# First x and k/v weights in four pairs of smaller pieces, with one more product of zeros ahead

## The diff under test

The first loads are cut into four pairs with two steps of k each (2 KB in each partition) in place of two pairs with four; each piece has a semaphore of its own, and the loop over the products waits four times in place of two. The order of the products and the total of bytes stay. One product of zeros is added ahead.

```diff
-        x_in = [sem(f"x_in{c}") for c in range(2)]
-        kv_in = [sem(f"kv_in{c}") for c in range(2)]
+        x_in = [sem(f"x_in{c}") for c in range(4)]
+        kv_in = [sem(f"kv_in{c}") for c in range(4)]
...
-            for c in range(2):
-                ks = slice(4 * c, 4 * c + 4)
+            for c in range(4):
+                ks = slice(2 * c, 2 * c + 2)
                 sp.dma_start(feat[:, ks, :], x_t[:, ks, :]).then_inc(x_in[c], 16)
                 sp.dma_start(slot("kv", k=KD)[:, ks, :], w_in[KV0 // 256, :, ks, :]).then_inc(kv_in[c], 16)
...
             pe.wait_ge(zeros_set, 1)
-            keep_busy(bank[0], 11)
+            keep_busy(bank[0], 12)
             pe.wait_ge(consts, 4)
...
-            for c in range(2):
+            for c in range(4):
                 pe.wait_ge(x_in[c], 16)
                 pe.wait_ge(kv_in[c], 16)
-                for k in range(4 * c, 4 * c + 4):
+                for k in (2 * c, 2 * c + 1):
```

## What the kernel has to compute

```python
def hybrid_mixer(x, w_in, b_in, sinks, w_o_attn, w_pool_mix, pool_scale, w_o_pool, w_out):
    proj = x @ w_in + b_in
    q, k, v, u, g_attn, g_pool = jnp.split(proj, SPLITS, axis=-1)
    ...
    y_attn = sliding_window_sink_attention(q, k, v, sinks) @ w_o_attn
    y_pool = multiscale_pool(u, w_pool_mix, pool_scale) @ w_o_pool
    merged = jax.nn.sigmoid(g_attn) * y_attn + jax.nn.sigmoid(g_pool) * y_pool
    return merged @ w_out

def reference(...):
    h = hybrid_mixer(x, ...)
    x = layer_norm(DEEPNORM_ALPHA * x + h, ln1_g[l], ln1_b[l])
    h = topk_moe(x, ...)   # act = (up + 1) * (gate * sigmoid(1.702 * gate)); act @ w_down[e]
    x = layer_norm(DEEPNORM_ALPHA * x + h, ln2_g[l], ln2_b[l])
```

## The kernel as it stood

| | |
|---|---|
| median of the runs | 1121.19 us |
| profiled execution: time, span | 1123.48 us, 1121.7 us |
| TensorE busy | 1068.2 us (95%) |
| DMA, whole span | 436.83 MB, mean 389 GB/s |
| DMA share, 128 to 224 us | 0.70, at 264 GB/s |
| DMA share, 517 to 1100 us | 1.00, at 429 GB/s; TensorE 544.16 of 583 us busy |
| waits of TensorE for gate/up weights | 38.4 us in 20 waits |
| x pieces (512 KB), issue to landing | 5.1 us (median of two) |
| k/v weight pieces (512 KB), issue to landing | 6.6 us (median of two) |

### Its profile

One profiled execution on the slowest core, in us unless ns is written; L12 is line 12 of the kernel. 1 busy time (PEld: TensorE's weight loads), 2 busy tenths in 40 slices (PEclk: granted clock), 3 DMA queues, 4 the chain that ended last, 5 costly groups with the idle time before them and its releaser, 6 DMA issues.

```text
span 1121.7 us, 11660 instructions
## 1 busy us (share of the span) xinstructions
PE 1068.2 (95%) x5137; PEld 552.4 (49%) x5137; DVE 236.7 (21%) x476; ACT 97.5 (9%) x165; POOL 26.7 (2%) x25
## 2 busy tenths in 40 slices
PE   9999999999999999999989998989899999998996
PEld 7888885454545454545343434343444344242442
DVE  0082112612121211212121211212121111021214
ACT  0021100200101010101010100010000000010101
POOL 3500000000000000000000000000000000000000
PEclk9999999999999999999999999999899999999998
DMA  9953866699999999999999999999999999999993
GB/s 294 410 227 126 330 256 225 242 430 429 428 426 432 432 431 431 434 428 430 428 434 432 428 431 428 431 432 427 433 431 429 429 432 428 432 430 430 427 420 143
DMA packets 28069, 436.83 MB, mean 389 GB/s; under 512 B 3536, under 2 KB 4112, under 8 KB 6032
## 3 DMA queue, kind: packets, MB, share of 16 engines
q1 hardware_dynamic: 27616, 435.81, 92.5%
q10 hardware_dynamic: 400, 0.23, 0.1%
HBM read 434.75 MB, written 1.05 MB: 389 GB/s over the span
## 4 chain that ended last, share of the span: by engine, by line
PE 62%; DMA 36%; DVE 1%; issue 0%; ACT 0%; SPq 0%; DVEq 0%
DMA arena<-in_w_gu_dram 35%; PE bank L916 24%; PE bank L679 12%; PE bank L959 10%; PE bank L875 4%; PE wide L883 3%; PE bank L791 1%; PE bank L819 1%; PE bank L899 1%; PE bank L927 1%; PE bank L947 1%; DMA arena<-in_w_in_dram 1%; PE bank L935 0%; PE bank L667 0%; PE bank L669 0%; PE wide L710 0%
## 5 line engine op out<-in xcount | busy, mean ns | idle before, releaser
L916 PE MATMUL bank<-arena,feat 128*64 128x512 f32 x2048 | 469.6, 607 | 38.6 <-DMA arena<-in_w_gu_dram 38.4
L916 PEld LDWEIGHTS bank<-arena,feat 128*64 128x64 f32 x2048 | 203.0, 140 | 289.9 <-issue 185.7
L959 PE MATMUL bank<-arena,work 128*64 128x512 f32 x1024 | 226.8, 595 | 0.5
L959 PEld LDWEIGHTS bank<-arena,work 128*64 128x64 f32 x1024 | 70.7, 137 | 140.9 <-issue 127.9
L1316 DVE TENSOR_SCALAR work<-bank 128x512 f32<-128x512 f32 x32 | 22.1, 692 | 419.3 <-PE bank L916 419.3
L679 PE MATMUL bank<-feat,arena 128*128 128x256 f32 x448 | 98.3, 380 | 0.0
L679 PEld LDWEIGHTS bank<-feat,arena 128*128 128x128 f32 x448 | 84.6, 190 | 12.3 <-issue 1.1
L1348 DVE COPY feat<-bank 64x512 f32<-64x512 f32 x32 | 22.0, 689 | 236.7 <-PE bank L947 236.7
L605 ACT ACTIVATE bank<-work 128x512 f32<-128x512 f32 x32 | 19.2, 601 | 477.6 <-DVE work L1316 477.6
L883 PE MATMUL wide<-feat,work 128*128 128x512 f32 x128 | 59.2, 605 | 0.9 <-DVE feat L1348 0.9
L875 PEld LDWEIGHTS bank<-work,xs 128*128 128x128 f32 x480 | 54.7, 192 | 9.4 <-issue 9.4
(11 more groups left out here) (147 smaller groups left out, 389.8 us busy)
## 6 DMA issues: line engine op xcount, KB each, us to landing
arena<-in_w_gu_dram SPq DMA_DIRECT2D x44, 4096.0 KB, 44.2
arena<-in_w_down_dram SPq DMA_DIRECT2D x22, 4096.0 KB, 45.5
arena<-in_w_gu_dram SPq DMA_DIRECT2D x18, 2048.0 KB, 18.4
arena<-in_w_gu_dram SPq DMA_DIRECT2D x32, 1024.0 KB, 13.1
arena<-in_w_down_dram SPq DMA_DIRECT2D x9, 2048.0 KB, 17.2
arena<-in_w_down_dram SPq DMA_DIRECT2D x16, 1024.0 KB, 15.7
arena<-in_w_in_dram SPq DMA_DIRECT2D x14, 1024.0 KB, 21.6
arena<-in_w_gu_dram SPq DMA_DIRECT2D x4, 3072.0 KB, 45.4
```

The lines of the kernel that those rows point to most:

```text
L916: mm = pe.matmul(ps[half * CAP:(half + 1) * CAP, :], xg[:, k, i, :], w[:, col:col + 512], start=(k == 0 and j == 3), stop=(last and j < 3))
L959: mm = pe.matmul(down_ps[part:part + CAP, :], actT[:, k % 4, k // 4, :], w[:, (k % 2) * D + half * 512:(k % 2) * D + (half + 1) * 512], st ...
```

## Measured

The edit hardly moved the run time (-0.17%).

The changed kernel takes 1120.95 us (median of 12 runs, 1119.89 to 1122.60); the kernel before, measured beside it, takes 1122.61 us (12 runs, 1120.95 to 1124.21). The ratio is 0.9983, with a 95% interval of 0.9976 to 0.9991: faster by 0.17%, or about 1.9 us, and between 1.0 and 2.7 us. The ratio is not the quotient of the two medians, which lie 1.66 us apart. The three runs of before that stand at the head of this document lay at the low end of what it takes.

The account below looks back on a forecast made before the run. Until about 17 us TensorE was taken to be held by the first pair of loads, then its own pace; 0.7 us from an earlier start plus 1.3 us from pace gave 2.0 us, so 1119.2 us, range 1117.8 to 1121.2.

Parts of the forecast that it names:

- The total: Whole kernel: a gain of 2.0 us, to 1119.2 us, range 1117.8 to 1121.2.
- the likelier case: Whole kernel: time within 0.2% of the kernel before, chance 0.55; faster by over 0.2% (below 1118.9 us) had 0.42.
- The start of the products: First k/v products: with a 512 KB first pair there by 5 to 6 us, they start at about 6.4 us, gaining 0.7.
- The pace: Eight k/v steps: without the gap the clock rises earlier; two steps going from 1.70 to 0.9 us, about 1.3 us taken.
- Carried to the end: Mixer and expert stream after the k/v products: the earlier start is carried through whole, 0.7 + 1.3 = 2.0 us.
- The way to the other side: Loads: four more issues at 0.43 us push later loads back 1.8 us, mixer weights come late, about 1123.0 us.
- the small chance given to slower: Whole kernel: the changed kernel comes out slower than the one before, chance 0.03.

## Afterwards

### Why the prediction was right, and where it was off

**The main cause.** Ahead of its first products TensorE stood idle for 1.15 us (1.71 us in a second trace), waiting for the first pair of loads. That gap kept its clock at the lower of its two levels (1.2 in place of 2.4 GHz), or brought it back there, through the first steps of the k/v projection. With the gap gone, the eight steps of the k/v projection took 7.60 us in place of 10.00, on top of a start 0.72 us earlier, so q0, the start of the projection to q behind them, began at 13.96 us in place of 17.08. The evidence that the gap is the cause: with the old loads and three more products of zeros, which only fill the gap, q0 began at 14.08 us, and the kernel's time was 0.9984 of the old one (0.9974 to 0.9993), not told apart from the full change with 0.9983 (0.9976 to 0.9991). Two traces show the gap itself at work, as in both the clock had risen while the zeros ran and the loads were the old ones: behind a gap of 1.71 us it fell again and q0 began at 15.99 us; with the gap filled it stayed up.

**The total.** Forecast was a gain of 2.0 us and a time of 1119.2 us, in a range of 1117.8 to 1121.2. Measured were a gain of about 1.9 us and 1120.95 us, near the upper end. With 0.17% the gain stayed just within the 0.2% that was held the likelier case. The gain was right; the level was not, because it was set from three runs of the kernel before with a median of 1121.19 us, and twelve gave 1122.61. The interval of the gain, up to 0.24%, doesn't settle on which side of 0.2% it lies. That the gain fits so well is partly luck: the traces give 2.5 us on average where the projection to q begins, more than the 2.0 forecast, and the timed runs show less than that at the end.

**The start of the products.** Forecast was 6.4 us and 0.7 us gained; it was 6.36 us and 0.72. The first pair, forecast for 5 to 6 us, was there by 5.3 us in the changed kernel (issued at 1.26 us, landed 4.0 us later): with only six products of zeros the first product started at 5.16 us, just after the weights had landed.

**The pace.** Forecast were 1.3 us from an earlier rise of the clock. This was the term that was mis-sized for the traces compared: it measured 2.40 us. In the second trace of each kernel the eight steps took 8.92 us before (7.07 to 15.99) and 7.83 us after (6.36 to 14.19), so 1.09 us. The mean of the two pairs is 1.75 us. The forecast read the rise off one trace and treated it as a fixed instant of the kernel. It isn't. The kernel before showed one execution with the clock low until 12.3 us, and one where it rose during the zeros, fell 1 us into the products and rose again at about 11.5 us. The granted clock there reads 0.50 from 9 to 11 us. The Trainium skill, "TensorE: Matmul & The Clock Gate", section "What's actually happening", says that the monitor behind this clock runs freely and doesn't start with the kernel, so that the moment of the change varies from run to run. The traces agree that it varies, with a rise at about 7.2 and 8 us in two executions of the changed kernel.

**Carried to the end.** The forecast was that the shift arrives whole. Up to the experts it does: 3.12 us at q0, 3.13 us at the first gate/up product, and the same 191.9 us from q0 to the experts in both traces of both kernels. Behind that one pair shows 3.27 us, but the stage is not that steady. From the first gate/up product to the last down projection it took 890.9 and 890.5 us in the two traces of the kernel before, 890.8 and 891.9 in those of the changed one, and 893.4 us with the gap filled by zeros over the old loads. With one added product of zeros over the old loads it took 892.9 us, with the small pieces and no added product 892.7, and with the small pieces and six products of zeros 891.3. So the five traces in which the experts began before 206.2 us average 892.3 us, and the three in which they began later average 890.9, which would be a gain partly given back. In the trace with the filled gap only 0.5 us of the 3.0 us at q0 was left at the last down projection. The four traces of the two kernels give at q0 a mean gain of (17.08 + 15.99 - 13.96 - 14.19) / 2 = 2.5 us, against 1.9 us measured at the end, whose interval (1.0 to 2.7 us) holds 2.5. Whether a part is given back in the stream bound by DMA, or the longer expert stages were chance, the runs don't settle; this step of the forecast is not shown.

**The way to the other side.** The case for slower was that four more issues push every later load back. The four issues came to 1.9 us (forecast was 1.8, where four times 0.43 us is 1.7): q0's weights were issued at 4.57 us in place of 2.67 and landed 8.6 us later, at about 13.2 us, which is 0.8 us later than in the kernel before (2.67 plus 9.7), and q0 began at 13.96 us. The margin was under 1 us. With one product of zeros fewer, in an execution where the clock rose early, it was used up: TensorE waited 0.39 us for the last pair and 0.45 us for q0's weights, and q0 began at 13.76 us. So the mechanism was there, and its cost was nil in the changed kernel; the small chance given to slower fits that.

**Parts of the change.** The small pieces alone, without the added product of zeros, gave 1120.35 us (ratio 0.9977, 0.9966 to 0.9988), the added product of zeros alone 1121.97 us (0.9988, 0.9976 to 0.9999). The intervals overlap, so their order is not shown. Both shorten the same gap, so their gains don't add. When the small pieces were kept and the gap was opened again, with six products of zeros, the time was 1121.83 us (0.9994, 0.9983 to 1.0005), although the products started 1.9 us earlier than in the kernel before. That interval overlaps a little with the one of the small pieces alone, and its trace has a second stretch at the lower clock, near 200 us, so the cost of the gap is not sized by this run.

### What to carry to other kernels

Filler products ahead of the first real ones should reach close up to them: read the idle time that the timeline gives in brackets at the first product, and close it, by more filler or by earlier data. An early start behind a gap can be worth nothing: with half the filler taken out the products started 1.2 us earlier than in the changed kernel, their first two steps ran at the lower clock, and the projection to q began 0.2 us later. Where a gain hangs on the moment of a clock change, one trace of each kernel isn't a measure of it; read two, and take the size from the timed runs.

### What the runs showed of the hardware

- A gap of 1.71 us just after the clock had risen was followed by a fall to the lower level, about 1 us after work had begun again (the product for k in 0.67 us, then in 1.02 and 1.06 us; granted clock 0.50), although TensorE was busy when the clock fell. A gap of 0.64 us in the same place, and gaps of 0.39 and 0.45 us in the middle of the steps, had no such effect. Gaps of 1.15 and 1.35 us were seen only with the clock still at the lower level; the rise then came 5.2 and 3.5 us after the products had started. Nothing between 0.64 and 1.71 us was seen with the clock up.
- The clock can rise on products of zeros in bf16 alone: in four traces the rise came while only zeros ran (11 of them in 4.29 and 4.44 us, 12 in 4.93, 14 in 5.72, where 11 took 4.88 us with the clock low throughout).
- The column of the granted clock reads 1.00 in the first microseconds even where products take nearly twice their time: in the first trace of the kernel before it is 1.00 from 8 to 12 us with the product for k at 1.06 us, in the second 0.50 from 9 to 11 us with the same duration. In these traces it shows the lower level only after a rise has been followed by a fall. Durations are the safer witness there.
- Four pairs of 512 KB and two pairs of 1 MB deliver the last weights 0.9 us apart: 4.09 us plus 6.6 in the changed kernel, 2.19 us plus 7.6 in the kernel before, so 10.7 against 9.8 us. The first pair came about 1.7 us earlier (5.3 against 7.0 us).
